# A fused transformer kernel: the three products of each split matmul go over both token tiles before the next kind

## The chip, the cores and the metric

The kernel runs on one core of a Trainium2 chip. The metric is the device time of one execution in microseconds (us), from the runs of the kernel; a profiled execution of the same program gives the trace from which rows are read. The engines are named as in the profile: PE is TensorE's matmul, PEld its weight load, DVE is VectorE, ACT is ScalarE, POOL is GpSimd and SP is SyncE, which issues the weight DMAs.

## What is computed

256 tokens of width 1024 go through two blocks. The first has two layers, each a gated feed-forward network (FFN), a mixer (attention and a short convolution) and a second FFN; the second block has a state-space mixer with a Fourier part and a mixture of 32 experts. Cut to the parts that the change touches:

```python
def swiglu(x, w_gate, w_up, w_down):
    return (jax.nn.silu(x @ w_gate) * (x @ w_up)) @ w_down

for l in range(2):
    h = swiglu(rms_norm(x, ffn1_norm_pre[l]), ffn1_w_gate[l], ffn1_w_up[l], ffn1_w_down[l])
    x = x + 0.5 * rms_norm(h, ffn1_norm_post[l])
    h = hybrid_mixer(rms_norm(x, mix_norm_pre[l]), ...)      # z = h @ w_in first
    x = x + rms_norm(h, mix_norm_post[l])
    h = swiglu(rms_norm(x, ffn2_norm_pre[l]), ...)
    x = x + 0.5 * rms_norm(h, ffn2_norm_post[l])
# second block, behind its state-space part:
#   z, f, gates = h @ w_in[...];  y_ssd = rmsnorm(y * silu(z)) @ w_ssd_out
#   y_four = fft2(f) @ w_four_out;  x = x + g1 * ((gate_f * y_four + gate_s * y_ssd) @ w_o);  then the experts
```

All data are float32; D_MODEL is 1024, D_FF is 2816.

## The kernel before

**Split matmuls.** A large product A @ W is done in the PE's float32r format, which drops low bits, so each operand is split into a high and a low part, and three products are added up in one PSUM bank: high by high, high by low, low by high. The helper matmul3 (line 391) issues the three one after the other, to one bank; all its matmuls show as L393 in the profile. The activations are the stationary operand (128 tokens by 128 of the inner dimension, called token tile m, of which there are MT = 2), the weights are the moving operand, up to 512 columns. Each matmul has its own weight load.

**Weights.** They stream from HBM in chunks of 128 x 4096 into a ring of three buffers. A chunk is split in two halves of 128 x 2048: ACT copies the high part (L361), DVE subtracts for the low part (L370), into two buffers that take turns. ACT may start on half h when PE has raised half_used for half h - 2.

**pe_wide** (line 396) computes one product of 256 tokens by 512 columns (280 in one case) with an inner dimension of 1024, eight steps k. Token tile 0 goes to the first of its two banks, tile 1 to the second. Each half of the weights holds four k. For each half, tile 0 has its 4 x 3 matmuls, then tile 1. Ahead of each tile's first matmul PE waits until that tile's bank is free (freed[m]); where xT has just been written, it also waits, for each tile and each four k, for the low part of xT (turn_lo). **pe_deep** (line 416) computes 256 tokens by 1024 columns into banks 0 to 3 (bank 2m + h for token tile m and column half h): for each k, for each m and h, the three products.

**Who uses them.** An FFN (pe_ffn, line 626) has five stages of a gate product (banks 0, 1) and an up product (banks 2, 3), and a last short one that does both (banks 0, 1). Between them stand the transposes of the stage before (L639). In each stage ACT applies Silu to bank 0 and then to bank 1 (L677), DVE multiplies with the up product (L713), and the gate product of the next stage waits for both Silus: silu(m) frees bank m. Then pe_deep does the down product. The mixer has four pe_wide (the first with turn_lo), the second block ten in a row, and three pe_deep. The first product after each norm over x has turn_lo: the normed x is transposed by PE (L537), ACT writes the high part (L547) and DVE the low part (L563), in the order tile 0, tile 1 for the first four k; then DVE splits a half of weights; then tile 0, tile 1 for the second four k. pe_between and pe_out, which also use matmul3, send 24 matmuls in a row to bank 7, and three to each of banks 0 to 3.

The order on each engine is the order of the code; there is no scheduler, and every wait is a semaphore written by hand. The experts run in a hardware loop (line 2460) whose number of rounds is read from stat_i.

Of the kernel before, what the change touches and what calls it, by code (L numbers as in the profile page):

```python
# [12 lines left out]
P = 128  # L13
SEQ = 256
MT = SEQ // P
D = 1024
KD = D // P
# [28 lines left out]
N_EXP, TOP_K = 32, 4  # L46
N_MOD = 6
SLOTS = 64
ROUNDS = SEQ // SLOTS
# [16 lines left out]
class Signals:  # L66
# [13 lines left out]
    def up(self, name, *key):  # L80

        step = 16 if name.startswith("dma_") else 1
        sem = self.sem(name)
        count = self.n[SHARED.get(name, name)] = self.n[SHARED.get(name, name)] + step
        if key:
            assert (name, key) not in self.marks, (name, key)
            self.marks[name, key] = count
        return sem, step

    def at(self, name, *key, back=0):  # L90


        sem, n = self.sem(name), self.known.get((name, key), 1)
        return sem, self.value(name, n, back)
# [142 lines left out]
class Kernel:  # L237
# [158 lines left out]
    def pe_wide(self, actT, banks, freed, turned=None):  # L396


        pe, at, up = self.nc.tensor, self.s.at, self.s.up
        k0 = 0  # L400
        while k0 < KD:
            half, w = self.pe_take()
            for m in range(MT):
                if k0 == 0 and freed[m]:
                    pe.wait_ge(*at(*freed[m]))
                if turned:
                    pe.wait_ge(*at("turn_lo", turned, m, k0 // 4))
                for k in range(half.k):
                    mm = self.matmul3(self.bank[banks[m]][:, 0:half.width], actT,
                                      (slice(None), k0 + k, slice(m * P, (m + 1) * P)), w, (slice(None), k),  # L410
                                      k0 + k == 0, k0 + k == KD - 1)
            k0 += half.k
            mm.then_inc(*up("half_used", half.h))
        return "half_used", half.h

    def pe_deep(self, actT, kt, part_ready, first=None):


        pe, at, up = self.nc.tensor, self.s.at, self.s.up
        k0 = 0  # L420
        while k0 < kt:
            half, w = self.pe_take()
            whole = k0 + half.k < kt or first is None
            for m0 in range(1 if whole else MT):
                for k in range(half.k):
                    if part_ready(k0 + k) and m0 == 0:
                        pe.wait_ge(*at(*part_ready(k0 + k)))
                    for m in (range(MT) if whole else (m0,)):
                        for h in range(2):
                            mm = self.matmul3(self.bank[2 * m + h][:, :], actT,  # L430
                                              (slice(None), k0 + k, slice(m * P, (m + 1) * P)),
                                              w, (slice(None), k, slice(h * 512, (h + 1) * 512)),
                                              k0 + k == 0, k0 + k == kt - 1)
                if not whole and m0 == 0:
                    mm.then_inc(*up("first_tile", first))
            k0 += half.k
            mm.then_inc(*up("half_used", half.h))
        return "half_used", half.h
# [2016 lines left out]
    def experts(self):  # L2455
        nc, s = self.nc, self.s
        self.before_experts()
        rounds = nc.values_load(self.stat_i[0:1, 0:1], min_val=1, max_val=ROUNDS,
                                skip_runtime_bounds_check_because="comparisons' 0 or 1, added up, plus 1")
        with nc.Fori(0, rounds) as r:  # L2460
            with nc.Fori(0, N_EXP) as e:
                s.loop(r * N_EXP + e)
                self.sp_expert(e * 6 + 6, "next")
                self.pe_expert()
                self.act_expert()
                self.dve_expert(e, r * N_EXP + e)
                s.loop_end()
        self.turns = rounds * N_EXP
# [19 lines left out]

    def pe_end(self):
        pe, after = self.nc.tensor, self.s.after_loop  # L2490
        pe.wait_ge(*after("yb", (0,), self.turns))
        pe.wait_ge(*after("PT", (0,), self.turns))
        self.pe_scatter("last_scattered", True)

    def act_end(self):
# [228 lines left out]
```

## Time and profile before

| | |
|---|---|
| Median of 3 runs | 3170.93 us (3168.88 to 3171.68) |
| Profiled execution, first to last instruction | 3164.9 us |
| PE busy | 2767.3 us (87%), 12686 matmul records |
| PEld busy | 1767.0 us (56%) |
| DVE busy | 1138.7 us (36%) |
| ACT busy | 862.3 us (27%) |
| Chain that ended last | PE 83%, DVE 8%, ACT 5% |
| Mean granted TensorE clock | 0.909 of full speed |

The profiled execution's own time isn't given apart from its span. The page shows one execution. An engine's busy time is the union of its instructions; a matmul's end is modelled, so its start-to-start distance says more than its length. The granted clock is 1.00 at 2.4 GHz and 0.50 at 1.2 GHz. Up to 2207 us the program runs the dense stages; from there to 3144 us the experts' loop runs, where the DMA engines are busy throughout.

### The profile page before, as it was taken

Reading aid. Unit: us, or ns where it says so; the run is one execution under the profiler, and the core shown is the slowest. Engines: PE = TensorE matmul, PEld = TensorE weight load, DVE = VectorE, ACT = ScalarE, POOL = GpSimd, SP = SyncE. Lnnn points to the kernel's source line nnn. Section 1 sums busy time; section 2 is a strip of 40 time slices with the busy share of each in tenths; the row PEclk is TensorE's granted clock in tenths of the full one; section 3 lists DMA queues with packets and bytes.
Section 4 is the critical chain, followed back from the end, with each engine's and each line's share of the span. In section 5 each row is a group of like instructions: output and inputs, shape, how many; then the busy total and the mean of one; then the engine's idle time right before and its main releaser. Section 6 shows DMA issues by size and latency. Waiting matters only on the chain.

```text
span 3164.9 us, 30996 instructions
## 1 busy us (share of the span) xinstructions
PE 2767.3 (87%) x12686; PEld 1767.0 (56%) x12686; DVE 1138.7 (36%) x1708; ACT 862.3 (27%) x1257; POOL 46.5 (1%) x104
## 2 busy tenths in 40 slices
PE   7998889998988899798657559876999999999997
PEld 5776667777765677445344448755434444443443
DVE  4444444454434444342454444443111111111112
ACT  4344243344442433222001013421111111111111
POOL 0000000000000000000000000000000000000000
PEclk9999899999998999897568559996999999999999
DMA  6444544454445344111001004414999999999999
GB/s 229 172 147 167 208 155 160 146 193 162 168 174 197 135 176 159 75 42 68 27 0 53 0 0 186 157 64 171 406 424 429 429 428 428 429 428 428 429 428 417
DMA packets 50727, 687.98 MB, mean 217 GB/s; under 512 B 5762, under 2 KB 6146, under 8 KB 9008
## 3 DMA queue, kind: packets, MB, share of 16 engines
q1 hardware_dynamic: 47632, 675.41, 53.1%
q0 software_dynamic: 3008, 11.33, 1.1%
q8 instruction: 64, 1.05, 0.1%
q14 instruction: 23, 0.19, 0.0%
HBM read 683.58 MB, written 1.05 MB: 216 GB/s over the span
## 4 chain that ended last, share of the span: by engine, by line
PE 83%; DVE 8%; ACT 5%; issue 2%; DMA 1%; POOL 0%; SPq 0%; DVEq 0%; ACTq 0%; POOLq 0%
PE bank L393 35%; PE bank L2369 21%; PE bank L1685 6%; PE bank L2316 4%; PE bank L2383 2%; PE bank L2359 2%; PE bank L1887 2%; PE bank L1881 2%; PE bank L1823 2%; ACT split_r L361 1%; DVE split_r L370 1%; PE bank L1872 1%; DMA ring<-in_stream 1%; DVE work L1940 1%; DVE work L1937 1%
## 5 line engine op out<-in xcount | busy, mean ns | idle before, releaser
L393 PE MATMUL bank<-split_r,xT_r 128*128 128x512 f32 (+1 forms) x3456 | 808.7, 395 | 86.3 <-ACT work L677 43.6
L393 PEld LDWEIGHTS bank<-split_r,xT_r 128*128 128x128 f32 x3456 | 655.6, 193 | 230.6 <-issue 85.0
L370 DVE TENSOR_TENSOR split_r<-ring,split_r 128x2048 fp32r<-128x2048 f32 (+1 forms) x200 | 454.2, 2273 | 640.7 <-ACT split_r L361 640.4
L361 ACT CAST split_r<-ring 128x2048 fp32r<-128x2048 f32 (+1 forms) x200 | 378.5, 1895 | 673.3 <-PE bank L393 670.4
L2369 PE MATMUL bank<-ring,work 128*64 128x512 f32 x1536 | 344.7, 598 | 1.4 <-DVE work L2333 1.4
L393 PE MATMUL bank<-split_r,work_r 128*128 128x512 f32 x1344 | 321.9, 402 | 0.0
L393 PEld LDWEIGHTS bank<-split_r,work_r 128*128 128x128 f32 x1344 | 257.2, 192 | 62.4
L2369 PEld LDWEIGHTS bank<-ring,work 128*64 128x64 f32 x1536 | 108.0, 138 | 229.9 <-issue 229.9
L2369 PE MATMUL bank<-split,work 128*64 128x512 f32 x1024 | 232.3, 595 | 0.0
L1685 PE MATMUL bank<-work,ring 128*128 128x512 f32 (+1 forms) x512 | 206.5, 561 | 3.3 <-DVE work L1955 2.1
L2419 DVE TENSOR_SCALAR work<-bank 128x512 f32<-128x512 f32 x32 | 22.2, 693 | 428.1 <-PE bank L2383 428.1
L1685 PEld LDWEIGHTS bank<-work,ring 128*128 128x128 f32 x512 | 100.7, 200 | 94.3 <-issue 85.8
L2369 PEld LDWEIGHTS bank<-split,work 128*64 128x64 f32 x1024 | 70.7, 137 | 130.0 <-issue 127.9
L1887 PE MATMUL bank<-work 128*128 128x64 f32 x256 | 59.6, 410 | 92.9 <-DVE work L1940 92.9
L2316 PE MATMUL bank<-work 128*128 128x64 f32 x1056 | 125.0, 278 | 0.0
L2316 PEld LDWEIGHTS bank<-work 128*128 128x128 f32 x1056 | 123.8, 196 | 1.5 <-issue 1.5
L2369 PE MATMUL bank<-work 128*64 128x512 f32 x512 | 115.3, 592 | 0.0
L1887 PEld LDWEIGHTS bank<-work 128*128 128x128 f32 x256 | 53.7, 310 | 101.2 <-DVE work L1940 101.2
L2421 DVE TENSOR_SCALAR work<-bank 128x512 f32<-128x512 f32 x32 | 22.2, 694 | 234.5 <-PE bank L2383 234.5
L2408 ACT COPY work<-bank 128x256 f32<-128x256 f32 x32 | 11.9, 373 | 286.0 <-PE bank L2390 286.0
L1754 DVE SCALAR_TENSOR_TENSOR work<-work 128x512 f32<-128x512 f32 (+1 forms) x128 | 87.9, 686 | 4.5
L1823 PE MATMUL bank<-work 128*128 128x512 f32 x48 | 49.0, 1123 | 40.9 <-DVE work L1835 40.9
(317 smaller groups left out, 2125.2 us busy)
## 6 DMA issues: line engine op xcount, KB each, us to landing
ring<-in_stream SPq DMA_DIRECT2D x218, 2048.0 KB, 9.0
split<-in_stream SPq DMA_DIRECT2D x66, 2048.0 KB, 15.6
work<-in_stream SPq DMA_DIRECT2D x33, 2048.0 KB, 14.1
ring<-in_stream SPq DMA_DIRECT2D x6, 1024.0 KB, 5.8
row<-in_rows POOLq DMA_DIRECT2D x6, 512.0 KB, 4.1
ring<-in_stream SPq DMA_DIRECT2D x2, 1120.0 KB, 6.1
work<-in_conv POOLq DMA_DIRECT2D x2, 768.0 KB, 5.6
x<-in_x SPq DMA_DIRECT2D x1, 1024.0 KB, 5.2
```

The costliest lines, as they stand in the source:

```text
L361: act.copy(hi, self.part(half)).then_inc(*up("half_hi", half.h))
L370: dve.tensor_tensor(lo, self.part(half), hi.bitcast(F32), ALU.subtract).then_inc(*(self.freed_up(half.chunk.c) if half.ends_chunk else up( ...
L393: mm = self.nc.tensor.matmul(out, a[x][a_at], w[y][w_at], start=start and n == 0, stop=stop and n == 2)
L1685: mm = pe.matmul(bank[n % 2][:, 0:(2 - s0) * SEQ], w[:, k, j * P:(j + 1) * P], self.h12[:, k, s0 * SEQ:2 * SEQ], start=(k == 0), stop=(k = ...
L1754: dve.scalar_tensor_tensor(a, src, wt, a, ALU.mult, ALU.add).then_inc(*(up("tap", n) if tap == 4 else up("tap")))
L1823: pe.matmul(bank[n % 2][:, :], self.B_tok[:, tile, g * P:(g + 1) * P], flat(self.decay[n % 2]), start=True, stop=True).then_inc(*up("state ...
L1881: mm = pe.matmul(bank[4 + half][:, hh * P:(hh + 1) * P], self.dA[:, tile, d, h:h + 1].broadcast_to([P, P]), tri, start=True, stop=True)
L1887: mm = pe.matmul(bank[6][:, (4 * half + hh) * HD2:(4 * half + hh + 1) * HD2], self.decay[half][:, hh, :], self.xdt[:, 4 * half + hh, :], s ...
L2316: mm = pe.matmul(bank[k // 4][:, k * SLOTS:(k + 1) * SLOTS], self.xs[:, m, k * P:(k + 1) * P], self.Pm[:, m, :], start=(m == 0), stop=(m = ...
L2359: mm = self.nc.tensor.matmul(self.bank[4 + 2 * m + h][:, :], self.PT[rows, m * P:(m + 1) * P], self.yb[rows, :], start=False, stop=stop)
L2369: mm = self.nc.tensor.matmul(self.bank[bank][h * SLOTS:(h + 1) * SLOTS, :], lhsT(k0 + k), w[:, k, h * 512:(h + 1) * 512], start=start and ...
L2383: mm = pe.matmul(bank[part][h * SLOTS:(h + 1) * SLOTS, :], self.sel[0:N_EXP, :], self.bias[0:N_EXP, part * D + h * 512:part * D + (h + 1) ...
```

## The change

In pe_wide the loops are now k, kind of product, token tile, and both tiles' waits stand ahead of the half's first matmul. In pe_deep they are k, kind of product, token tile, column half (in the last half of an FFN's down product, where token tile 0 is finished first, the tile is fixed and only the column half changes). Besides that, values_load ahead of the experts' loop gets its bounds check, and PE reads the number of rounds again behind the loop.

```diff
--- before.py
+++ after.py
@@ -405,10 +405,11 @@
                     pe.wait_ge(*at(*freed[m]))
                 if turned:
                     pe.wait_ge(*at("turn_lo", turned, m, k0 // 4))
-                for k in range(half.k):
-                    mm = self.matmul3(self.bank[banks[m]][:, 0:half.width], actT,
-                                      (slice(None), k0 + k, slice(m * P, (m + 1) * P)), w, (slice(None), k),
-                                      k0 + k == 0, k0 + k == KD - 1)
+            for k in range(half.k):
+                for n, (x, y) in enumerate(((0, 0), (0, 1), (1, 0))):
+                    for m in range(MT):
+                        mm = pe.matmul(self.bank[banks[m]][:, 0:half.width], actT[x][:, k0 + k, m * P:(m + 1) * P],
+                                       w[y][:, k], start=k0 + k == 0 and n == 0, stop=k0 + k == KD - 1 and n == 2)
             k0 += half.k
             mm.then_inc(*up("half_used", half.h))
         return "half_used", half.h
@@ -425,12 +426,12 @@
                 for k in range(half.k):
                     if part_ready(k0 + k) and m0 == 0:
                         pe.wait_ge(*at(*part_ready(k0 + k)))
-                    for m in (range(MT) if whole else (m0,)):
-                        for h in range(2):
-                            mm = self.matmul3(self.bank[2 * m + h][:, :], actT,
-                                              (slice(None), k0 + k, slice(m * P, (m + 1) * P)),
-                                              w, (slice(None), k, slice(h * 512, (h + 1) * 512)),
-                                              k0 + k == 0, k0 + k == kt - 1)
+                    for n, (x, y) in enumerate(((0, 0), (0, 1), (1, 0))):
+                        for m in (range(MT) if whole else (m0,)):
+                            for h in range(2):
+                                mm = pe.matmul(self.bank[2 * m + h][:, :], actT[x][:, k0 + k, m * P:(m + 1) * P],
+                                               w[y][:, k, h * 512:(h + 1) * 512], start=k0 + k == 0 and n == 0,
+                                               stop=k0 + k == kt - 1 and n == 2)
                 if not whole and m0 == 0:
                     mm.then_inc(*up("first_tile", first))
             k0 += half.k
@@ -2455,8 +2456,7 @@
     def experts(self):
         nc, s = self.nc, self.s
         self.before_experts()
-        rounds = nc.values_load(self.stat_i[0:1, 0:1], min_val=1, max_val=ROUNDS,
-                                skip_runtime_bounds_check_because="comparisons' 0 or 1, added up, plus 1")
+        rounds = nc.values_load(self.stat_i[0:1, 0:1], min_val=1, max_val=ROUNDS)
         with nc.Fori(0, rounds) as r:
             with nc.Fori(0, N_EXP) as e:
                 s.loop(r * N_EXP + e)
@@ -2488,8 +2488,9 @@
 
     def pe_end(self):
         pe, after = self.nc.tensor, self.s.after_loop
-        pe.wait_ge(*after("yb", (0,), self.turns))
-        pe.wait_ge(*after("PT", (0,), self.turns))
+        turns = pe.value_load(self.stat_i[0:1, 0:1], min_val=1, max_val=ROUNDS) * N_EXP
+        pe.wait_ge(*after("yb", (0,), turns))
+        pe.wait_ge(*after("PT", (0,), turns))
         self.pe_scatter("last_scattered", True)
 
     def act_end(self):
```

On PE, at the start of the first FFN's first gate product, before (split_r is the split weights, xT_r the split activations; freed and half_lo tell that a half of weights is split):

```order
L393 MATMUL bank<-split_r,xT_r 128x512 [waits turn_lo,half_lo]
L393 MATMUL bank<-split_r,xT_r 128x512 x11
L393 MATMUL bank<-split_r,xT_r 128x512 [waits turn_lo]
L393 MATMUL bank<-split_r,xT_r 128x512 x11
L393 MATMUL bank<-split_r,xT_r 128x512 [waits turn_lo,freed0]
L393 MATMUL bank<-split_r,xT_r 128x512 x11
L393 MATMUL bank<-split_r,xT_r 128x512 [waits turn_lo]
L393 MATMUL bank<-split_r,xT_r 128x512 x11
L393 MATMUL bank<-split_r,xT_r 128x512 [waits half_lo]
```

and now:

```order
L411 MATMUL bank<-split_r,xT_r 128x512 [waits turn_lo,half_lo]
L411 MATMUL bank<-split_r,xT_r 128x512 x23
L411 MATMUL bank<-split_r,xT_r 128x512 [waits turn_lo,freed0]
L411 MATMUL bank<-split_r,xT_r 128x512 x23
L411 MATMUL bank<-split_r,xT_r 128x512 [waits half_lo]
```

Token tile 1's turn_lo has moved from the thirteenth matmul of each half to the first, where it joins tile 0's (waits for one semaphore are named once).

On PE, at the second gate product of the same FFN (silu is raised once for each bank), before:

```order
L393 MATMUL bank<-split_r,xT_r 128x512 [waits silu,half_lo]
L393 MATMUL bank<-split_r,xT_r 128x512 x11
L393 MATMUL bank<-split_r,xT_r 128x512 [waits silu]
L393 MATMUL bank<-split_r,xT_r 128x512 x11
L393 MATMUL bank<-split_r,xT_r 128x512 [waits freed2]
L393 MATMUL bank<-split_r,xT_r 128x512 x23
```

and now:

```order
L411 MATMUL bank<-split_r,xT_r 128x512 [waits silu,half_lo]
L411 MATMUL bank<-split_r,xT_r 128x512 x23
L411 MATMUL bank<-split_r,xT_r 128x512 [waits freed2]
L411 MATMUL bank<-split_r,xT_r 128x512 x23
L411 MATMUL bank<-split_r,xT_r 128x512 [waits hid,half_lo]
```

The wait for the second Silu has moved from the thirteenth matmul to the first.

On PE, the start of an FFN's down product in pe_deep (work_r holds the split hidden activations), before (bankN is the bank that is written):

```order
L393 MATMUL bank0<-split_r_49,work_r_51 128x512 [waits hT_lo,half_lo]
L393 MATMUL bank0<-split_r_49,work_r_51 128x512 x2
L393 MATMUL bank1<-split_r_49,work_r_51 128x512 x3
L393 MATMUL bank2<-split_r_49,work_r_51 128x512 x3
L393 MATMUL bank3<-split_r_49,work_r_51 128x512 x3
```

and now:

```order
L432 MATMUL bank0<-split_r_49,work_r_51 128x512 [waits hT_lo,half_lo]
L432 MATMUL bank1<-split_r_49,work_r_51 128x512
L432 MATMUL bank2<-split_r_49,work_r_51 128x512
L432 MATMUL bank3<-split_r_49,work_r_51 128x512
L432 MATMUL bank0<-split_r_49,work_r_51 128x512
L432 MATMUL bank1<-split_r_49,work_r_51 128x512
```

Three in a row to one bank have become one, with the same waits.

## Rows read from the trace of the kernel before

**Rows 1.** The page's chain that ended last, by line, shares of the span.
```profile
PE bank L393 35%; PE bank L2369 21%; PE bank L1685 6%; PE bank L2316 4%; PE bank L2383 2%; PE bank L2359 2%; PE bank L1887 2%; PE bank L1881 2%; PE bank L1823 2%; ACT split_r L361 1%; DVE split_r L370 1%; PE bank L1872 1%; DMA ring<-in_stream 1%; DVE work L1940 1%; DVE work L1937 1%
```

**Rows 2.** The page's groups: line, engine, shapes, count | busy us, mean ns | idle before.
```profile
L393 PE MATMUL bank<-split_r,xT_r 128*128 128x512 f32 (+1 forms) x3456 | 808.7, 395 | 86.3 <-ACT work L677 43.6
L393 PE MATMUL bank<-split_r,work_r 128*128 128x512 f32 x1344 | 321.9, 402 | 0.0
```

**Rows 3.** L393 in stretches (us): PE, PEld busy (count), clock, DMA share, GB/s.
```profile
100.00:118.00 18.00, 18.00 (x81) 14.88 (x81) 1.00 0.54 187
208.00:226.00 18.00, 18.00 (x78) 14.47 (x78) 1.00 0.69 261
```

**Rows 4.** Instructions in order of time, PE, four neighbours: start us, us, what.
```profile
2142.64 0.39 PE L393 MATMUL bank<-split_r,xT_r 128*128 128x512 f32 x1
...
2142.86 0.39 PE L393 MATMUL bank<-split_r,xT_r 128*128 128x512 f32 x1
...
2143.09 0.39 PE L393 MATMUL bank<-split_r,xT_r 128*128 128x512 f32 x1
...
2143.32 0.39 PE L393 MATMUL bank<-split_r,xT_r 128*128 128x512 f32 x1
```

**Rows 5.** The chain that ended last, in order of time: start us, us, what.
```profile
47.11 23.43 PE bank L393 x96
73.19 22.06 PE bank L393 x96
...
952.35 5.73 PE bank L393 x24
...
1325.86 6.88 PE bank L1685 x16
```

**Rows 6.** One line, L393: PE idle before it until (us, times).
```profile
  ACT work L677: 43.6, 20
...
  DVE xT_r L563: 11.5, 10
```

**Rows 7.** Instructions in order of time, ACT and PE, a gate product's start.
```profile
121.80 0.68 ACT L677 ACTIVATE work<-bank,stat 128x512 f32<-128x512 f32 x1
...
122.38 0.68 ACT L677 ACTIVATE work<-bank,stat 128x512 f32<-128x512 f32 x1
...
122.62 3.68 PE L393 MATMUL bank<-split_r,xT_r 128*128 128x512 f32 x15 [1.79 <-ACT work L677]
```

**Rows 8.** Instructions in order of time, PE and DVE, an FFN's start.
```profile
650.05 5.70 PE L393 MATMUL bank<-split_r,xT_r 128*128 128x512 f32 x24 [0.47 <-DVE xT_r L563]
656.43 1.39 PE L393 MATMUL bank<-split_r,xT_r 128*128 128x512 f32 x5 [0.68 <-DVE xT_r L563]
...
650.13 1.13 DVE L563 SCALAR_TENSOR_TENSOR xT_r<-bank,cols,xT_r 128x128 fp32r<-128x128 f32 x4 [0.22 <-ACT xT_r L547]
...
655.16 2.16 DVE L563 SCALAR_TENSOR_TENSOR xT_r<-bank,cols,xT_r 128x128 fp32r<-128x128 f32 x8
```

**Rows 9.** PE's starts after three idle stretches; then whole stretches, clock behind the counts.
```profile
303.22 6.95 PE L1061 MATMUL bank<-ring,work 128*32 128x256 f32 x50 [2.94 <-DVE work L1383]
...
373.51 1.29 PE L913 MATMUL bank<-work 128*128 128x64 f32 x8 [2.77 <-DVE work L1391]
...
675.67 1.63 PE L393 MATMUL bank<-split_r,xT_r 128*128 128x512 f32 x6 [2.67 <-ACT work L677]
...
303.00:306.00 3.00, 2.78 (x14) 1.29 (x16) 0.17 (x1) 0.00 (x0) 0.83 (x2) 0.50 0.94 223
...
374.40:377.00 2.60, 1.81 (x8) 1.25 (x7) 2.53 (x3) 1.72 (x9) 0.00 (x0) 0.50 0.76 302
...
676.00:679.00 3.00, 3.00 (x15) 2.45 (x14) 2.58 (x3) 0.10 (x1) 0.00 (x0) 1.00 0.35 74
```

**Rows 10.** PE behind the loop, and one load of stat_i (ns) by PE's sequencer.
```profile
3145.25 1.99 PE L2359 MATMUL bank<-work 64*128 64x512 f32 x8 [0.69 <-ACT work L2413]
...
L2458 PEldq TENSOR_LOAD <-stat_i x1: 490/490/490, 2203.4 to 2203.4; - x1
```

## The prediction, made before the changed kernel ran

> **What bounds the kernel now.** I read the chain of waits first. L393, the helper that issues the split matmuls, carries 35% of it, more than any other line [rows 1]; so the changed matmuls lie on the path, and a nanosecond on each of them, or a wait ahead of them, is paid in full. The table of groups says how many there are [rows 2]: 3456 that read xT_r and 1344 that read work_r. 384 of the first kind come from helpers that the change leaves alone; 4416 are moved: 2880 of 512 columns and 96 of 280 in pe_wide, 1344 with work_r and 96 with xT_r in pe_deep.
>
> The second thing to see is their pace. In 18 us there are 81 matmuls that read xT_r, or 78 that read work_r [rows 3]. A record that overlaps an end of the window is counted too, and one lasts 0.39 us, so the pitch is 18.39/81 = 227 ns and 18.39/78 = 236 ns; a count is good to one record, so 225 to 230 and 233 to 239. 512 columns at 2.4 GHz are 213 ns, so 14 to 20 ns of each matmul are something else. The change would have to take them away to gain.
>
> The third is who waits. TensorE stood still ahead of L393 for 43.6 us in 20 places until the Silu at L677 was done, and for 11.5 us in 10 places until the low half of xT was written at L563 [rows 6].
>
> **Does the bank of the neighbour matter?** This is the term with the largest possible size, so it comes first. The kernel before already has both cases. In the last pe_deep (from 2135 us, stationary xT_r) each bank gets three matmuls and then the next bank's turn comes. Among any three steps in a row one goes from one bank to another. The starts are 2142.64, 2142.86, 2143.09, 2143.32 [rows 4]: steps of 0.22, 0.23, 0.23 us, none shorter by the 14 ns in question beyond the rounding. The sharper test is the mean: pe_between sends 24 in a row to bank 7, and the run took 5.73 us [rows 5]; less 0.39 for the last record, and 0.3 for the first step after a wait, 5.04/22 = 229 ns. pe_wide changes banks every 12th and has 227. Going from no change in 24 to one in 12 to one in 3 leaves the pitch where it was. And the plain FP32 matmuls of L1685, 16 records one after the other into one bank, take 6.88 us [rows 5], 430 ns a record, which is 512 columns twice (the clock is up), or 215 ns for each pass over 512 columns: neighbours in one bank can run at nearly 213. So the 14 ns belong to this kind of matmul and not to the bank. I take 0 for the new order of banks. Bounds: with every step falling to 215 ns, 2976 x 12 + 96 x 12 + 1344 x 19 ns = 62 us gained (the 96 are pe_deep's from xT_r; the 280 column ones are counted at the same 12); with every xT_r step rising to the 234 ns that work_r shows at the low end of its count, 3072 x 7 ns = 22 us lost, which no row excludes, since no two neighbours before have stationary tiles of different token tiles except where a bank changes.
>
> The Trainium skill has a rule that speaks for a gain: TensorE: Matmul & The Clock Gate, section Back-to-back issue gap, gives N/2.4 + 2.5 ns for a warm isolated matmul, 216 ns for 512 columns. It agrees with L1685 (215) and not with L393 (227); if the new order brought these to it, the gain would be some 60 us, the same as the bound above.
>
> **The change, part by part.**
>
> *The two waits of pe_wide come together.* Before, tile 0's 12 matmuls ran after the wait for tile 0, and only then came the wait for tile 1. Now both waits stand ahead of the first matmul. Who is late? At a gate stage of the FFN, PE ends the transposes of the stage before and idles 1.79 us for the Silu of tile 0 [rows 7]. ACT starts it at 121.80 and that of tile 1 at 122.38, each 0.68 long. PE started at 122.62, 0.14 after the first's end; the second ends at 123.06, so PE will start at 123.20: **0.58 us later**. Tile 1's wait was covered by tile 0's 12 matmuls (2.7 us), and this cover is gone. It holds for all 20 places of [rows 6] (stages 1 to 5 of four FFNs): 20 x 0.58 = **11.6 us**. Nothing else gets earlier: ACT has its split and its Silus in the same order, and waits for half_used, which is raised at the end of both tiles as before.
>
> At pe_wide's other places the second wait is over anyway: for the up products (DVE writes hid of the stage before while PE is in the gate product, which takes 11 us) and in the mixer and the ten dense products, where the evictions of the banks are done a product ahead.
>
> *The waits on xT's low half* (turn_lo) come together too, at the first product after each of six norms. In the one at 650 us, DVE ends tile 1 of the first four k at 650.13 + 1.13 = 651.26; then, after its split, the second four k of both tiles in eight instructions from 655.16 on, 2.16 us [rows 8]. PE started at 650.05 and, after 24 matmuls, at 656.43, each some 0.14 behind tile 0. Now it starts at 651.40; 24 matmuls end at 656.9, but tile 1's second part is there only at 655.16 + 2.16 = 657.32: PE goes on at 657.46. Loss: 657.46 - 656.43 = 1.03. Four places look like this (233, 650, 859, 1063 us): 4.1 us. At the other two (19, 435) the clock is down when PE starts; 1.35 us of such time hold 3 matmuls, which cost 3 x 0.227 = 0.7 later, and a little of it hides behind the second wait: 0.6 each, 1.2. Together **5.3 us** (bounds: 0 if the second part hides all, 6 x 1.35 = 8.1).
>
> *What the longer idle does to the clock.* The 20 idle stretches are 16 of 1.79 us, which grow to 2.37; one of 2.67, which grows to 3.25; and three of some 4.1 behind a load of ACT's table (16 x 1.79 + 2.67 + 3 x 4.1 = 43.6), where the clock falls already. Rows at both sides [rows 9]: after idle of 2.94 us (300 us; the same at 927) and of 2.77 (370; the same at 998) the granted clock stands at 0.50 in the stretch behind, 1.2 GHz; after 2.67 (673 us) it stayed 1.00, and it stayed up after all 16 of 1.79. 2.37 lies 0.57 above what never fell and 0.40 below what fell four times in four: I let 10 of 16 fall, and the long one. The price is in the chain: 96 matmuls took 22.06 us with the clock up, and 23.43 after a drop [rows 5], so 1.37 us each: 11 x 1.37 = **15.1 us** (bounds 0 and 17 x 1.37 = 23.3). At the four warm turned places PE idles 1.35 us more between short transposes; I let two of them fall, at 1.37 less the half us that the second wait hides anyway: **1.7 us**.
>
> By the Trainium skill (the same page, HAM oscillation) it is a long gap between bursts that makes the clock oscillate and a short one does no harm. The trace agrees for 1.79 and disagrees with any single edge, since 2.67 held and 2.77 fell; read strictly, the page would let none of the 16 fall, which is the second case below.
>
> *The rest.* pe_deep has its waits where they were, and all its banks are freed at the same points: 0. The number of matmuls and of weight loads (0.19 us, beside a matmul of 0.23) is unchanged. values_load gets a bounds check, two instructions on each engine, once, ahead of a 939 us loop: 0 to 0.3. PE reads the number of rounds once more at its end: 0.49 us for such a load [rows 10], while PE there idles 0.69 until L2413 is done [rows 10]: 0, at most 0.5.
>
> **Sum.** 11.6 + 5.3 + 15.1 + 1.7 = 33.7 us on the profiled span of 3164.9, so 3198.6. The median of the runs shown is 3170.9, 6.0 above the span (what lies around it); with the same 6.0 the time is 3204.6, say **3205**.
>
> **The rivals.**
> 1. *Forecast*: pitch as before, waits and clock drops: 3190 to 3220, point 3205. Chance 0.57.
> 2. *Waits alone*: no stretch of 2.37 us lets the clock fall. 17 us: 3188. For it: 2.67 held once. Against: that is one, and four slightly longer ones fell. Chance 0.17.
> 3. *The change does what it says*: banks that alternate free the 14 to 20 ns. Then 62 us come back against 34 lost: 3205 - 62 = 3143, faster. It wins as soon as the pitch falls by 34/4416 = 8 ns. Against it stand [rows 4, 5]: the pitch doesn't depend on how often the bank changes now. For it: nothing in the trace shows a change at every matmul. Chance 0.10.
> 4. *A small gain in pitch* (6 to 9 ns) cancels the waits: within 0.2%. Chance 0.05.
> 5. *Slower than forecast*: with the stationary tile changed at every matmul, steps rise to 234 ns: 3205 + 22 = 3227. Chance 0.11.
>
> **The numbers.** The measurement of this kernel can tell about 0.2% (6 us). Faster by more: rival 3, 0.10. Same: 0.05. Slower: 0.57 + 0.17 + 0.11 = 0.85. The range 3182 to 3222 takes in cases 1 and 2 with their bounds and leaves out 3, 4 and most of 5, two in ten.
>
> **What would show it.** In the trace of the changed kernel: the idle ahead of the gate products 2.37 instead of 1.79 us, put down to L677 (its total 43.6 grown to 55); L563's places with a first start 1.35 later; runs of 96 that are 22.06 us in some stages and 23.4 in others, at clock 0.50 in their first us; counts of 81 and 78 matmuls in 18 us unchanged. I am wrong if the count in 18 us is 84 or more (rival 3: 18.39/0.215 = 85), or if all the runs stay at 22.06 (rival 2), or if something starts that waits for banks in pe_deep.

## The result, and the profile after

| | before | changed |
|---|---|---|
| Median of 4 runs | 3169.90 us (3166.91 to 3171.68) | 3212.86 us (3207.51 to 3214.08) |
| Profiled execution, first to last instruction | 3164.9 us | 3210.4 us |
| Ratio of the times, 95% interval | | 1.0135 (1.0121 to 1.0149) |

The changed kernel is slower by 43.0 us; the profiled spans differ by 45.5. The forecast was 3205, 34 us slower, with a range of 3182 to 3222: the sign and the range held, and 9 us were missing. (Before has one run more here than in the table ahead of the prediction, so its median is 3169.90.)

The page of the changed kernel: part 1, the groups of the three helpers' lines (new lines L411 in pe_wide and L432 in pe_deep; L393 is what pe_between and pe_out still issue) and the last lines of one view, the idle time of PE ahead of L411 by what ended it (us, times). They answer to [rows 2] and [rows 6]; all other line numbers are one higher than before.

```profile
PE 2797.8 (87%) x12686; PEld 1785.4 (56%) x12686; DVE 1138.9 (35%) x1708; ACT 862.4 (27%) x1257; POOL 46.4 (1%) x104
...
L411 PE MATMUL bank<-split_r,xT_r 128*128 128x512 f32 (+1 forms) x2976 | 712.6, 403 | 81.4 <-ACT work L678 55.2
L432 PE MATMUL bank<-split_r,work_r 128*128 128x512 f32 x1344 | 321.2, 401 | 0.0
L393 PE MATMUL bank<-split_r,xT_r 128*128 128x512 f32 x384 | 97.8, 415 | 22.1 <-DVE xT_r L1295 9.6
```

```profile
  ACT work L678: 55.2, 20
  DVE xT_r L564: 17.3, 7
```

The Silu waits have grown from 43.6 to 55.2 us in the same 20 places. The busy time of PE has grown by 30.5 us with the number of matmuls unchanged. Two views say that this is not the pitch (the time from the start of one matmul to the start of the next). First, the changed lines in stretches, as in [rows 3]: 81 and 79 matmuls in 18 us.

```profile
78.00:96.00 18.00, 18.00 (x81) 14.88 (x81) 1.00 0.50 175
```

```profile
210.00:228.00 18.00, 18.00 (x79) 14.46 (x78) 1.00 0.46 159
```

A sharper reading of the same is the ten dense products of the second block, 480 matmuls in a row, from the chain of the kernel before and then of the changed one:

```profile
1898.14 111.58 PE bank L393 x480
```

```profile
1943.37 111.56 PE bank L411 x480
```

Second, the chain in order of time: start, length and count of the runs of matmuls of the first FFN, then some of the third.

```profile
76.39 22.02 PE bank L411 x96
...
101.65 23.66 PE bank L411 x96
...
128.54 23.67 PE bank L411 x96
...
155.44 12.80 PE bank L411 x48
...
700.96 22.06 PE bank L411 x96
...
806.91 11.16 PE bank L411 x48
```

The same 96 matmuls take 22.0 or 23.66 us, the same 48 take 11.16 or 12.80. PE with ACT, in order of time, ahead of two of these runs (what ended the idle in brackets), and the stretch at the start of the one at 700.96 (PE busy, PEld busy, granted clock, DMA share, GB/s):

```profile
101.65 0.84 PE L411 MATMUL bank<-split_r,xT_r 128*128 128x512 f32 x2 [2.37 <-ACT work L678]
```

```profile
127.14 1.26 ACT L678 ACTIVATE work<-bank,stat 128x512 f32<-128x512 f32 x2
128.54 3.05 PE L411 MATMUL bank<-split_r,xT_r 128*128 128x512 f32 x8 [2.37 <-ACT work L678]
```

```profile
103.00:105.00 2.00, 2.00 (x6) 1.52 (x6) 0.50 0.78 180
```

```profile
700.96 2.32 PE L411 MATMUL bank<-split_r,xT_r 128*128 128x512 f32 x9 [3.25 <-ACT work L678]
```

```profile
701.50:704.00 2.50, 2.50 (x12) 2.06 (x11) 1.00 0.49 102
```

PE starts behind the second Silu (127.14 + 1.26 + 0.14 = 128.54), after 2.37 us instead of 1.79, as worked out. At 103 us the granted clock is 0.50 (1.2 GHz) and the run costs 23.66 - 22.02 = 1.64 us more. At 701.5, behind an idle of 3.25 us, it is 1.00. (A run of 96 or 48 that took 1.6 us longer in this way is called a fall below.)

### The profile page after: what moved, and what is told of

The parts are those of the page before. It is cut to its first block, busy times and chain, and to the rows that moved or that the text cites. A ratio compares the mean times of both kernels' runs of the same rounds, so it can differ in the third digit from the quotient of the medians.

```text
span 3210.4 us, 31001 instructions
## 1 busy us (share of the span) xinstructions
PE 2797.8 (87%) x12686; PEld 1785.4 (56%) x12686; DVE 1138.9 (35%) x1708; ACT 862.4 (27%) x1257; POOL 46.4 (1%) x104
## 4 chain that ended last, share of the span: by engine, by line
PE 84%; DVE 7%; ACT 5%; issue 2%; DMA 1%; POOL 0%; SPq 0%; DVEq 0%; ACTq 0%; POOLq 0%
PE bank L411 22%; PE bank L2370 21%; PE bank L432 11%; PE bank L1686 6%; PE bank L2317 4%; PE bank L393 3%; PE bank L2384 2%; PE bank L2360 2%; PE bank L1888 2%; PE bank L1882 2%; PE bank L1824 2%; ACT split_r L361 1%; DVE split_r L370 1%; PE bank L1873 1%; DMA ring<-in_stream 1%
## 5 line engine op out<-in xcount | busy, mean ns | idle before, releaser
L411 PE MATMUL bank<-split_r,xT_r 128*128 128x512 f32 (+1 forms) x2976 | 712.6, 403 | 81.4 <-ACT work L678 55.2
L411 PEld LDWEIGHTS bank<-split_r,xT_r 128*128 128x128 f32 x2976 | 578.5, 197 | 210.5 <-issue 87.4
L432 PE MATMUL bank<-split_r,work_r 128*128 128x512 f32 x1344 | 321.2, 401 | 0.0
L432 PEld LDWEIGHTS bank<-split_r,work_r 128*128 128x128 f32 x1344 | 256.5, 191 | 62.5
L393 PE MATMUL bank<-split_r,xT_r 128*128 128x512 f32 x384 | 97.8, 415 | 22.1 <-DVE xT_r L1295 9.6
L393 PEld LDWEIGHTS bank<-split_r,xT_r 128*128 128x128 f32 x384 | 76.6, 202 | 39.8 <-issue 13.6
```

The lines of the kernel that those rows point to most:

```text
L393: mm = self.nc.tensor.matmul(out, a[x][a_at], w[y][w_at], start=start and n == 0, stop=stop and n == 2)
L411: mm = pe.matmul(self.bank[banks[m]][:, 0:half.width], actT[x][:, k0 + k, m * P:(m + 1) * P], w[y][:, k], start=k0 + k == 0 and n == 0, st ...
L432: mm = pe.matmul(self.bank[2 * m + h][:, :], actT[x][:, k0 + k, m * P:(m + 1) * P], w[y][:, k, h * 512:(h + 1) * 512], start=k0 + k == 0 a ...
```

## The experiments

All times are medians; each "before" is the kernel before, run beside these variants on the same chip, so its median moves by some 2 us from one experiment to the next, and a difference of a few us between kernels of different experiments is not resolved. Variants of the kernel before have both end edits (the bounds check of values_load and PE's second read) unless said otherwise, so that each differs from the kernel that it is compared with in one thing.

**1. The end edits alone.**

> The kernel before with only the two edits around the experts' loop: the bounds check of values_load and PE's second read of the number of rounds. My theory: nothing of the 43 us lies there, the ratio to before is 1.000 within 0.1% (at most 0.5 us). A rival that puts the loss on the checks would need some tens of us here.

```diff
-        rounds = nc.values_load(self.stat_i[0:1, 0:1], min_val=1, max_val=ROUNDS,
-                                skip_runtime_bounds_check_because="comparisons' 0 or 1, added up, plus 1")
+        rounds = nc.values_load(self.stat_i[0:1, 0:1], min_val=1, max_val=ROUNDS)
...
+        turns = pe.value_load(self.stat_i[0:1, 0:1], min_val=1, max_val=ROUNDS) * N_EXP
```

Measured: 3168.04 us against 3167.45, ratio 1.0000 (0.9990 to 1.0009). Both cost nothing that can be measured. In the changed kernel PE's first matmul behind the second read still stands behind an idle of 0.69 us, ended by ACT, as in [rows 10]; the read fits into it:

```profile
3190.44 1.99 PE L2360 MATMUL bank<-work 64*128 64x512 f32 x8 [0.69 <-ACT work L2414]
```

The prediction counted two instructions for the bounds check on each engine; in the changed kernel's trace they stand on SP alone, and once more on PE for its own second read. Nothing in the sum hangs on it.

**2 and 3. Waits without the order, order without the waits.** The change does two things to pe_wide. waits_first keeps the old order of matmuls, tile after tile, and only moves both tiles' waits ahead of the first. order_only has the new order in pe_deep and wherever pe_wide has no wait of a tile, and keeps each tile's 12 matmuls behind its own wait where it has one.

> The order of the matmuls stays that of before (token tile 0's twelve, then tile 1's), in pe_deep too; only the waits of both tiles stand ahead of the half's first matmul (with end_only's edits). My theory: the waits and what the longer idle does to the clock are the whole loss, so the time is that of the changed kernel, 3209 to 3217 us, with L677 ending 55 us of idle in 20 places. Rival: alternating banks or stationary tiles cost or gain something of their own; then this differs from the changed kernel by more than 4 us. Rival: only the waits count, 3187.

```diff
                     pe.wait_ge(*at(*freed[m]))
                 if turned:
                     pe.wait_ge(*at("turn_lo", turned, m, k0 // 4))
+            for m in range(MT):
                 for k in range(half.k):
```

> The changed kernel, but where a half of pe_wide has waits of the two tiles, tile 0's matmuls run ahead of tile 1's wait as before; every other half, and all of pe_deep, has the new order with alternating banks. My theory: the order of the banks is worth nothing, 3167 to 3173 us, 81 and 78 matmuls in 18 us as before. Rival: the new order itself costs, then it is slower than before by 5 us or more; or it gains, and is faster by 5 us or more.

```diff
+            apart = turned or (k0 == 0 and (freed[0] or freed[1]))
+            for m0 in range(MT if apart else 1):
+              for m in ((m0,) if apart else range(MT)):
...
+                    for m in ((m0,) if apart else range(MT)):
+                        mm = pe.matmul(...)
```

Measured: waits_first 3213.17 us against 3167.45, ratio 1.0131 (1.0112 to 1.0150), the changed kernel's ratio (1.0135) within the noise. order_only 3167.62 us, ratio 0.9999 (0.9990 to 1.0009). By its code it has 2976 of the 4416 matmuls in the new order; the other 1440 belong to halves with a wait of their own and stay tile after tile. So the waits are the whole loss and the order of the banks is worth nothing, in either direction, to about 3 us in 2976 matmuls, 1 ns each. waits_first against the changed kernel compares the two orders on all 4416, and the run of 480 above, 111.58 against 111.56 us, is sharper still: less than 0.1 ns each. The same shows in the rows. The idle ahead of the matmuls in waits_first, then its chain in order of time:

```profile
  ACT work L678: 55.2, 20
```

```profile
102.83 23.66 PE bank L393 x96
...
701.11 23.64 PE bank L393 x96
```

and two stretches of order_only, of pe_wide (L413, partly in the new order here) and of pe_deep (L434, all in the new order), with its group:

```profile
76.00:94.00 18.00, 18.00 (x81) 14.92 (x80) 1.00 0.55 191
```

```profile
200.00:218.00 18.00, 18.00 (x79) 14.47 (x78) 1.00 0.43 140
```

```profile
L413 PE MATMUL bank<-split_r,xT_r 128*128 128x512 f32 (+1 forms) x2976 | 684.9, 391 | 64.5 <-ACT work L680 43.6 <-DVE xT_r L566 11.9 <-DVE split_r L370 8.9
```

81 and 79 again, with idle of 43.6 and busy time of 684.9 instead of 712.6 us. In waits_first the run behind the long idle (701.11) fell, which in the changed kernel held, and so did all twelve runs of 96 behind 2.37 us, while the four of 48 held: which of the sixteen fall is not fixed by the length of the idle.

**4. The idle filled.** If the long runs are the clock's, work for PE in the idle must take them away and leave the waits.

> The changed kernel with eight more matmuls of 128x512 (high part of xT by itself, into a bank that nobody reads) behind the transposes of stages 1 to 4 of each FFN, where PE waits 2.37 us for the two Silus: 16 places, 1.8 us each, of no use to the result. My theory: the clock doesn't fall at these 16 places any more, and 12 runs of 96 or 48 matmuls lose their 1.6 us: 3213 - 19 = 3194 us, though the kernel does more. Rival: the idle isn't what lowers the clock, or the added matmuls delay the next product: 3213 or more.

```diff
                 hidden_turned(i - 1, 512)
+                b = 4 + (2 * i) % 4
+                if i >= 2:
+                    pe.wait_ge(*at("hT_lo", st, 2 * i - 3))
+                for _ in range(8):
+                    pe.matmul(self.bank[b][:, :], self.xT[0][:, 0, 0:P], self.xT[0].rearrange("p k n -> p (k n)")[:, 0:512],
+                              start=True, stop=True)
```

It adds to the changed kernel, at the 16 places where 1.79 us became 2.37, eight matmuls whose result nobody reads. Measured: 3192.20 us against 3167.45, ratio 1.0068 (1.0050 to 1.0086), so 20.7 us below the changed kernel's median (and by the two ratios 1.0135 and 1.0068 some 21), by adding work. PE in order of time at one place, then the chain:

```profile
98.53 2.09 PE L654 MATMUL bank<-xT_r 128*128 128x512 f32 x8
101.15 5.02 PE L411 MATMUL bank<-split_r,xT_r 128*128 128x512 f32 x21 [0.53 <-ACT work L684]
```

```profile
101.15 22.04 PE bank L411 x96
...
126.42 22.06 PE bank L411 x96
```

All sixteen runs behind the fillers are at 22.0 or 11.2 us. Twelve falls at 1.64 are 19.7 us, and 20.7 were measured.

**5 and 6. One kind of wait at a time.** silu_waits_first puts only the waits on the Silus (and the other freed ones) ahead and leaves turn_lo with its tile; turn_waits_first does only the reverse. Both keep the old order of matmuls.

> The order of before, with only the waits for free banks (the two Silus) both ahead of token tile 0; the waits for xT's low half stay with their tile. It splits the loss in its two parts. My theory: 20 waits of 0.58 us are 11.6, twelve falls of the clock of 1.6 us are 19, and two of the three starts behind ACT's table load lose 1.2 each: 33 us, 3201 us. The turn_lo part would be the other 10. Rival: it is nearly all in the Silu part (3210), or half and half (3190).

```diff
                     pe.wait_ge(*at(*freed[m]))
+            for m in range(MT):
                 if turned:
```

> The order of before, with only the waits for xT's low half (turn_lo, six places, two halves each) both ahead of token tile 0; the Silu waits stay with their tile. The other part of the loss. My theory: 5 us of waiting and falls of the clock at four of the six places, of 1.4 us each: 10 us, 3178 us. It and the Silu part (33 us) then add up to the changed kernel's 43. Rival: the two parts interact by where the clock falls, and this one is 15 us or more, as the distance of the two kernels with early Silus (16) says.

```diff
-                if turned:
-                    pe.wait_ge(*at("turn_lo", turned, m, k0 // 4))
+                for t in ((0, 1) if m == 0 else ()):
+                    if turned:
+                        pe.wait_ge(*at("turn_lo", turned, t, k0 // 4))
```

Measured: silu_waits_first 3202.54 us against 3169.12, ratio 1.0101 (1.0083 to 1.0119), 33.4 us; turn_waits_first 3176.52 us against 3166.93, ratio 1.0035 (1.0022 to 1.0048), 9.6 us. Together 43.0 us, the changed kernel's loss: the two parts add up, though to the tenth only by luck, since the intervals are some 6 and 4 us wide on each side.

**7, 8 and 9. The Silus earlier.** If the loss is a wait for ACT, the larger gain lies in the 1.79 us that the kernel before already idles. There ACT splits one more half of weights ahead of the Silus, a half that it can start only when PE has ended the up product. ACT in order of time in the trace of before, up to the Silu at 121.80 of [rows 7]:

```profile
119.99 1.90 ACT L361 CAST split_r<-ring 128x2048 fp32r<-128x2048 f32 x1 [3.47 <-PE bank L393]
```

silu_early_old puts the Silus ahead of that split, with the old order of matmuls and the old waits; silu_early_new does the same in the changed kernel; silu_early_order in order_only.

> The order of before, and on ACT the two Silus of a stage stand ahead of the last of the stage's four weight splits instead of behind it (five stages of four FFNs). The split before it ends at 116.5 in the trace of before and the gate product was done at 109, so the Silus end 3 us before PE is through with the up product. My theory: the 20 idle stretches ahead of the gate product go, 16 x 1.79 + 2.67 + 3 x 4.1 = 43.6 us, and three cold starts with them, 1.4 each: 3168 - 48 = 3120 us. Rival: something else is late next, the second half's split for instance, and gives part of it back: 3135 or more.

> The changed kernel with the same move of the Silus on ACT: PE still waits for both ahead of the first matmul, but both are done. My theory: the order costs nothing and the Silu waits cost nothing here, only the six turn_lo places are left: 8 to 12 us above the same edit on the order of before, some 3130 us. Rival: the alternating order costs by itself when PE has no idle; then the distance is over 20 us. Rival: it gains when PE is never waiting; then it is below the other.

> Early Silus, and the alternating order of banks wherever a half of pe_wide has no wait of its own for a tile, and in all of pe_deep; each tile's waits stay with it. My theory: 3113 us, as early Silus on the order of before: the order of the banks is worth nothing even where PE has no idle ahead of the gate product. Rival: the order costs by itself, and the 16 us between the two kernels with early Silus are partly its doing; then 3118 or more.

```diff
-            self.act_split(4 if i < N_GU else 2)
+            self.act_split(3 if i < N_GU else 2)
             act.wait_ge(*at(*self.gate_done[i]))
...
                                scale=self.stat[:, m:m + 1]).then_inc(*up("silu", st, i, m))
+            if i < N_GU:
+                self.act_split(1)
```

| | median us | before | ratio (95%) |
|---|---|---|---|
| silu_early_old | 3113.00 | 3169.12 | 0.9821 (0.9804 to 0.9837) |
| silu_early_new | 3129.40 | 3169.12 | 0.9876 (0.9860 to 0.9893) |
| silu_early_order | 3114.14 | 3166.93 | 0.9837 (0.9820 to 0.9853) |

The first is 56 us faster than before (50.4 by the profiled spans) and so the fastest kernel of this case, with the old order of matmuls. ACT, then PE, in order of time in silu_early_old:

```profile
83.99 1.26 ACT L677 ACTIVATE work<-bank,stat 128x512 f32<-128x512 f32 x2
87.56 1.91 ACT L361 CAST split_r<-ring 128x2048 fp32r<-128x2048 f32 x1 [2.32 <-PE bank L393]
```

```profile
87.37 1.03 PE L639 MATMUL bank<-consts,work 128*128 128x128 f32 x8
88.16 4.13 PE L393 MATMUL bank<-split_r,xT_r 128*128 128x512 f32 x17
```

The Silus run while PE does the up product, and the matmuls follow the transposes with no idle. A stage lasts 22.68 us, the distance of two runs in its chain, instead of 24.72: 2.04 us each, 0.25 more than the idle, since the run of 96 is now 21.8 us long and has no first step behind a wait. 16 x 2.04 = 32.6; the long idle 2.7; three behind ACT's table some 12.3, and the three falls behind them 3 x 1.4: 52 of the 56 us.

silu_early_new still lies 16.4 us above silu_early_old (12.1 by the profiled spans). With the Silu waits gone only turn_lo is left to differ, and the order. silu_early_order says that the order is worth nothing here either, to about 5 us: its median is 1.1 us above silu_early_old's and its ratio 0.0016, but they were run beside different runs of before. In its rows nothing of the order shows: the run of 480 has the same 227 ns. So 16.4 us stand against the 8 to 12 expected and the 9.6 of turn_waits_first. In both traces the clock fell at all five turned places behind the start; it was low for over 5 us of the run at four of them here (96 matmuls in 24.69 us at 221.48) and at two of them there. Two low stretches that are some 2 us longer cost, by an estimate from these lengths, 2 us; where the rest of the 7 us comes from isn't shown. The same place in both, PE in order of time, in the new and in the old order, then a stretch of the first:

```profile
628.06 7.25 PE L411 MATMUL bank<-split_r,xT_r 128*128 128x512 f32 x20 [1.82 <-DVE xT_r L564]
```

```profile
622.29 5.70 PE L393 MATMUL bank<-split_r,xT_r 128*128 128x512 f32 x24 [0.47 <-DVE xT_r L563]
```

```profile
628.50:631.00 2.50, 2.50 (x7) 1.93 (x7) 1.40 (x1) 2.47 (x4) 0.00 (x0) 0.50 0.11 39
```

Behind short transposes and an idle of 1.82 us instead of 0.47 the clock is at 0.50.

**10, 11 and 12. What then sets the pitch?** The bank doesn't. xT_r matmuls have 227 ns and work_r ones 233 to 234, in every kernel so far; the tiles lie at different places in SBUF. The kernel before says already that it goes neither with the order nor with the helper: the mean distance between starts at full clock is 227 ns for xT_r in pe_wide (twelve in a row to a bank) and also in the last pe_deep (three in a row), and 233 ns where pe_deep reads work_r in the FFNs. Three kernels move tiles: xT_moved puts xT behind work (it is otherwise the kernel before with the end edits); xT_first has the early Silus and xT at the bottom of SBUF; acts_first has the early Silus and both xT and work at the bottom, which pushes the ring and the split buffers up.

> The order of before; xT is allocated behind the work buffer instead of ahead of it, so its stationary tiles lie at other addresses in SBUF and work's lie 16 KB lower; nothing else changes. It asks where the pitch of 234 ns comes from that the matmuls with a stationary tile in work_r have against 227 with xT_r. Theory A: the address decides; then the counts of 81 and 78 matmuls in 18 us change place or one of them moves. Theory B: it goes with something else of these products; then 227 and 234 stay as they are, and the time stays within 0.2%.

```diff
-        self.xf, self.xr = self.both("xT", 2 * KD * SEQ)
-        self.xT = [view(self.xr, j * KD * SEQ, KD, SEQ) for j in range(2)]
...
         self.work, self.work_r = self.both("work", WORK)
+        self.xf, self.xr = self.both("xT", 2 * KD * SEQ)
+        self.xT = [view(self.xr, j * KD * SEQ, KD, SEQ) for j in range(2)]
```

> Early Silus on the order of before, and xT allocated at the bottom of SBUF, ahead of the ring (88 KB lower); the split weights, which are the moving operand, lie 16 KB higher. Moving xT up by some 100 KB had raised its pitch from 227 to 234 ns. Theory A1: the absolute address of the stationary tile decides and 88 KB is already low: 227 as before, 3113 us. Theory A2: the lower the better, some matmuls fall below 227, up to 3456 x 7 ns = 24 us faster. Theory A3: the place relative to the moving operand decides; then it may rise to 234 again, 3137 us.

> The same, and the work buffer behind xT at the bottom too, so all stationary tiles of the split matmuls lie below 110 KB and the split weights at 156 to 188 KB. Theory A1 (absolute address of the stationary tile): the 1344 matmuls with work_r fall from 234 to 227, 9 us faster than early Silus alone, 3104 us. Theory A3 (relative to the moving operand, or the moving operand's own address): work_r stays at 234 or xT_r rises to it, 3113 to 3137 us.

Measured: xT_moved, one run, 3193.06 us (before 3166.93); xT_first 3113.10 us (ratio 0.9826, 0.9810 to 0.9843); acts_first 3132.41 us (ratio 0.9885, 0.9868 to 0.9901), both against 3169.24. Stretches with xT_r in this order, and for acts_first one with work_r:

```profile
104.00:122.00 18.00, 18.00 (x79) 14.46 (x78) 1.00 0.53 183
```

```profile
90.00:108.00 18.00, 18.00 (x81) 14.88 (x80) 1.00 0.50 177
```

```profile
90.00:108.00 18.00, 18.00 (x79) 14.57 (x78) 1.00 0.43 142
...
160.00:178.00 18.00, 18.00 (x80) 14.57 (x79) 1.00 0.31 117
```

And the chain, one run of 96 of each:

```profile
101.67 22.73 PE bank L393 x96
```

```profile
88.41 21.81 PE bank L394 x96
```

```profile
89.97 22.31 PE bank L394 x96
```

The ten dense products in a row, in xT_first and in acts_first:

```profile
1844.91 111.56 PE bank L394 x480
```

```profile
1862.03 114.66 PE bank L394 x480
```

In xT_moved a run of 96 takes 22.73 instead of 22.06 us, 7 ns per matmul; on 3456 of them that is 24 of the 26 us that the run is slower. It is one run, but its whole trace has this pitch. So the place of a tile does what no order of banks did. But it is no rule for the stationary tile's address alone: xT lies at the same place in xT_first and acts_first, and the pitch differs by 0.50/96 = 5.2 ns in the FFNs and by 3.10/480 = 6.5 ns in the dense products, 2976 x 5.2 + 480 x 6.5 = 18.6 us. For work_r in the FFNs' down products the mean distance between starts at full clock fell from 233.3 to 232.4 ns, 1344 x 0.9 = 1.2 us back: 17.4 of the 19.3 us between the two. What the place of the moving tile, or its distance from the stationary one, does remains open.

## Why the prediction was right, and where its sizes were off

**The Silu waits: right to the tenth.** 20 x 0.58 = 11.6 us forecast, 55.2 - 43.6 = 11.6 measured. It was worked out from the starts and lengths of two instructions of ACT.

**The clock at those places: right mechanism, too small.** Forecast: 10 of 16, and the long one, at 1.37 us, 15.1 together. In the changed kernel 12 of 16 fell (all but those before 76.39, 533.85, 806.91 and 1209.69), the long one held, and each cost 1.64: 19.7 us. Two things were wrong in the step. The price was taken from the run behind a load of ACT's table (23.43 us from 47.11 on [rows 5]), and there part of the time at the low clock had passed while PE still stood idle. PE in stretches, with the clock behind the counts, in before and then in the changed kernel:

```profile
46.70:47.10 0.40, 0.00 (x0) 0.50 0.00 0
47.20:49.90 2.70, 2.70 (x7) 0.50 0.66 152
```

```profile
101.65:102.00 0.35, 0.35 (x2) 1.00 0.00 0
102.10:105.40 3.30, 3.30 (x10) 0.50 0.58 156
48.40:54.20 5.80, 5.80 (x14) 0.50 0.90 331
```

At 101.65 the run begins with the clock still up, and all of the low stretch falls into it. And the long idle was said to fall for being longer, when in one kernel 3.25 held and 2.37 fell; in waits_first the long one fell and four of 2.37 held. That the number of falls came out near 10 is a guess that went well: it was put between two rows, and no run shows what decides it. A cost was left out altogether: the starts behind the table load, which were said to fall already, got longer. The clock is low from 48.40 to 54.20 now, and the run of 96 takes 24.83 us at 48.34, where it was 23.43 [rows 5], and 24.42 at 479.28; the third, at 1129.04, stayed. That is about 2.4 us. Sum: 11.6 + 19.7 + 2.4 = 33.7, where 26.7 + 0 stood in the forecast. silu_waits_first measured 33.4, but its own trace adds up a little differently: 12 of the 16 fell and the long one too (23.67 us at 691.61), 11.6 + 21.3 + 2.5 = 35.4, against a profiled span 35.5 us longer than before's. Experiment 4 shows the falls directly: with the idle filled, none of the sixteen fell, and 20.7 us came back.

The Trainium skill (TensorE: Matmul & The Clock Gate, section HAM oscillation), taken as a rule on PE's idle alone, would have had none of the 16 fall, since it has only longer gaps between bursts make the clock oscillate. The trace disagrees: with some 1 us of 128-column transposes just ahead, 2.37 us was enough in 12 of 16 cases, and 1.82 us behind the transposes of a norm was enough at four of the five places behind the start.

**The turned places: 9.6 measured, 7.0 forecast.** The term was 5.3 of waits and 1.7 for two falls in four. PE and DVE in order of time at the place of [rows 8] in the changed kernel:

```profile
672.83 1.13 DVE L564 SCALAR_TENSOR_TENSOR xT_r<-bank,cols,xT_r 128x128 fp32r<-128x128 f32 x4 [0.22 <-ACT xT_r L548]
...
674.10 7.07 PE L411 MATMUL bank<-split_r,xT_r 128*128 128x512 f32 x23 [1.82 <-DVE xT_r L564]
```

The start is 1.35 later, as worked out (idle 1.82 for 0.47), but 23 matmuls then take 7.07 us where 24 took 5.70: the clock fell. It did so at all four places where it had been up before (runs of 96 of 23.6 to 24.9 us at 243.63, 674.10, 894.58 and 1100.71), not at two of them. Two more falls at 1.64, less the half us that hides behind the second wait, are 2.3 us more, and the two forecast ones at 1.64 instead of 1.37 another 0.5: 9.8 against 9.6 measured. The nearness is partly luck: the falls are counted in the changed kernel's trace, the 9.6 us come from turn_waits_first with some 4 us of noise, and in its trace the clock fell at all five places, 435 us included (24.57 us at 438.11), while its profiled span is only 8.3 us longer, since low stretches elsewhere move too. One place went the other way, which I had not foreseen. At 435 us the clock was low before; in the changed kernel the same place, now at 451.98, has it up, behind the same idle of 1.82 us, and there the second part is the next wait, 0.34 long:

```profile
451.98 5.72 PE L411 MATMUL bank<-split_r,xT_r 128*128 128x512 f32 x24 [1.82 <-DVE xT_r L564]
458.04 2.31 PE L411 MATMUL bank<-split_r,xT_r 128*128 128x512 f32 x9 [0.34 <-DVE xT_r L564]
```

**The order of banks: 0, confirmed** (order_only, the runs of 480), and the reasoning from rows of before held: three pitches in three patterns of banks had been the same. That what is left above 213 ns belongs to this kind of matmul was half of it at best: where a tile lies is worth 7 ns (xT_moved). Its other support, that a plain float32 record of 430 ns is two passes over 512 columns, is a reading that no run tests. Rival 3, the one on which everything would have turned, falls with it, and so does rival 4. The Trainium skill's figure (TensorE: Matmul & The Clock Gate, section Back-to-back issue gap, 216 ns at 512 columns) was not met by these matmuls in any kernel run here: 227 to 234 ns. **Rival 5** (the pitch rises to 234 with the stationary tile changed at every matmul) falls too: the changed kernel has 81 in 18 us. The 7 ns are real, but they go with the place of the tiles, not with their order. **Rival 2** (waits alone) falls by the runs of 23.66 us and by experiment 4. **The end edits: 0, confirmed.**

## What to carry to other kernels

A loop that is regrouped to alternate its targets also moves every wait inside it to the front: work out what each of the first group's instructions was covering, from the start times of the producer, before asking what the new order gains. An idle stretch here cost its own length and, where TensorE's clock fell behind it, 1.6 us more. Look for what the producer does ahead of the thing that is waited for: an ACT instruction that itself waits for TensorE, placed ahead of the Silus, cost 56 us here with the falls of the clock that went with it, nearly as much as the 62 us that the prediction allowed the banks at most.

## What the runs showed of the hardware

- The order in which float32r matmuls of 512 columns go to PSUM banks, twelve or three in a row or one each, makes no difference to their pitch: ratio 0.9999 (0.9990 to 1.0009) with 2976 of them changed (order_only), and 480 in a row take 111.58 or 111.56 us (before, changed).
- Their pitch depends on where the operands lie in SBUF: 227, some 232 or 234 ns with the same instructions (runs of 96 in 21.8 us in xT_first, 22.3 in acts_first and, with a first step behind a wait, 22.7 in xT_moved). The rule behind it is open.
- Whether the clock falls is not told by the length of the idle alone: in the changed kernel it held after 3.25 us once and fell after 2.37 twelve times of sixteen. One fall cost 1.6 us on 96 matmuls, and eight useless matmuls in each idle stretch took it away (filled_new, 20.7 us).
